# The opening of an RWKV layer: norm, keys' mix and splitting in one pipeline over eight chunks

### What is the reference?

```python
hn = rms_norm(h, mix_norm[layer])              # over 1024 features of each of 272 tokens

def rwkv7_time_mix(h, mu, w_r, w_k, w_v, ...):
    xx = jnp.pad(h, ((0, 0), (1, 0), (0, 0)))[:, :L] - h     # token in front minus this token
    xr, xw, xk, xv, xa, xg = [h + xx * mu[i] for i in range(6)]
    r = xr @ w_r
    k = xk @ w_k
    v = xv @ w_v
    ...
```

### Which lines change?

VectorE multiplies a chunk of the norm and mixes the keys of the chunk before in the same loop. The keys' mix is now `(1 - mu) * h + mu * h_in_front`: ScalarE makes the second term shifted by one token, VectorE adds the first. The difference to the token in front, which the five other mixes still need, is taken later, in the loop over the key projection's weight blocks. ScalarE's table load for the sigmoid comes after the loop and no longer before it. In the norms that are given a weight block to split (the one here and the one that ends the first block), the eighth sum and its square come ahead of the second half of the first block's split. Column 0 of the shifted tile is set to zero.

```diff
@@ -537,10 +537,9 @@
                     square(k)
                 act_split_half(act, first, 0, 0)
                 act_split_half(act, first, 1, 0)
-                for k in range(4, 7):
+                for k in range(4, 8):
                     square(k)
                 act_split_half(act, first, 0, 1)
-                square(7)
                 act_split_half(act, first, 1, 1)
             act_rstd(act, use, n)
 
@@ -560,21 +559,22 @@
             nc.vector.tensor_scalar(RS[:, 0, 0:n], PS[:, bank, 0:n], 1.0 / count, EPS, ALU.mult, ALU.add)\
                 .then_inc(mean_ready, 1)
 
-        def dve_norm(dve, use, x, n, gain, dest, bank=0, add=None, first=None):
+        def dve_norm(dve, use, x, n, gain, dest, bank=0, add=None, first=None, multiply=True):
             if add:
                 for k in range(4):
                     add(k)
                 if first is not None:
                     dve_split_half(dve, first, 0, 0)
                     dve_split_half(dve, first, 1, 0)
-                for k in range(4, 7):
+                for k in range(4, 8):
                     add(k)
                 if first is not None:
                     dve_split_half(dve, first, 0, 1)
-                add(7)
             dve_mean(dve, use, n, bank)
             if first is not None:
                 dve_split_half(dve, first, 1, 1)
+            if not multiply:
+                return
             dve.wait_ge(rstd_ready, use + 1)
             for k in range(KC):
                 nc.vector.scalar_tensor_tensor(out=dest[:, k, 0:n], in0=x[:, k], scalar=gain[:, k:k + 1],
@@ -2506,9 +2506,10 @@
         GN = [arena(8192, KC, TC), RS.rearrange("p a b -> p (a b)")[:, 0:KC * TC].rearrange("p (k t) -> p k t", k=KC)]
         EC = sb("chunk_decay", [P, KC, len(R_WIDTHS)])
         MU1 = sb("one_minus_k_a", [P, KC])
+        KEPT_MU = sb("one_minus_key_mix", [P, KC])
 
         rs = {k: sem("rwkv_" + k) for k in (
-            "lora_act", "lora_products", "lora_loaded", "mixed", "kv_taken", "r_taken", "decay_taken", "gate_taken",
+            "lora_act", "lora_products", "lora_loaded", "shifted", "mixed", "kv_taken", "r_taken", "decay_taken", "gate_taken",
             "factor", "sq", "ssum", "ssum_taken", "sroot", "cum", "ex", "bonus_sum", "keys_ready", "packed", "decayed",
             "grams", "gram_taken", "turned", "turned_taken",
             "ax_ready", "ax_taken", "xax_ready", "x_new", "xaxt_ready", "xt_new",
@@ -2596,10 +2597,17 @@
                 if k % 4 == 3:
                     mm.then_inc(rs["bonus_sum"], 1)
 
-        def act_rwkv_in(act):
+
+        def act_rwkv_in(act, norm):
             block, _ = BLOCKS["mix_in", 1]
+            for k in range(KC + 1):
+                if k < KC:
+                    act.wait_ge(normed_ready, KC * NORMED[norm] + k + 1)
+                    nc.scalar.activation(XS[:, k, 1:S2], H[:, k, 0:S2 - 1], ACT.Copy, scale=vec("mu", 2 * KC + k, 1)).then_inc(rs["shifted"], 1)
+                if k:
+                    act.wait_ge(rs["mixed"], k)
+                    nc.scalar.activation(RV[0][0][:, k - 1], XS[:, k - 1], ACT.Copy).then_inc(act_high, 1)
             act.preload_act_table(ACT.Sigmoid)
-            act_parts(act, ("r", 0), XS, RV[0][0], rs["mixed"], 0)
             for i in range(KC):
                 act_split(act, block + i + SPLIT)
                 act.wait_ge(blocks_done, block + i + 1)
@@ -2652,7 +2660,7 @@
                 if i == 14:
                     nc.scalar.activation(EX_PREV[:, :, 1:S2], AC[:, :, 0:S2 - 1], ACT.Exp, scale=-DECAY).then_inc(rs["ex"], 1)
 
-        def dve_rwkv_in(dve):
+        def dve_rwkv_in(dve, norm):
             block, _ = BLOCKS["mix_in", 1]
             high, low = zip(*RV)
 
@@ -2672,16 +2680,27 @@
                                                op0=ALU.mult, op1=ALU.mult).then_inc(rs["r_taken"], 1)
 
             dve_chain.later(nc.vector.tensor_scalar(MU1[:, :], vec("k_a"), -1.0, 1.0, ALU.mult, ALU.add))
+            dve_chain.later(nc.vector.tensor_scalar(KEPT_MU[:, :], vec("mu", 2 * KC, KC), -1.0, 1.0, ALU.mult, ALU.add))
+            dve_chain.later(nc.vector.memset(LT[:, 2], 0.0))
+            dve_chain.later(nc.vector.memset(XS[:, :, 0:1], 0.0))
+            dve_chain.settle()
+            dve.wait_ge(rstd_ready, norm + 1)
+            gain = vec("mix_g", KC, KC)
+            for k in range(KC + 2):
+                if k < KC:
+                    nc.vector.scalar_tensor_tensor(out=H[:, k], in0=X[:, k], scalar=gain[:, k:k + 1], in1=RS[:, 2],
+                                                   op0=ALU.mult, op1=ALU.mult).then_inc(normed_ready, 1)
+                if 1 <= k <= KC:
+                    dve.wait_ge(rs["shifted"], k)
+                    nc.vector.scalar_tensor_tensor(out=XS[:, k - 1], in0=H[:, k - 1], scalar=KEPT_MU[:, k - 1:k], in1=XS[:, k - 1],
+                                                   op0=ALU.mult, op1=ALU.add).then_inc(rs["mixed"], 1)
+                if k >= 2:
+                    low_part(0, k - 2)
+            dve.wait_ge(normed_ready, KC * (NORMED[norm] + 1))
             dve_chain.later(nc.vector.tensor_scalar(SQ[:, :, 0:1], H[:, :, 0:1], -1.0, None, ALU.mult))
-            dve_chain.later(nc.vector.memset(LT[:, 2], 0.0))
-            for k in range(KC):
-                dve_chain(nc.vector.tensor_tensor(SQ[:, k, 1:S2], H[:, k, 0:S2 - 1], H[:, k, 1:S2], ALU.subtract))
-                variant(2, XS, k)
-                if k:
-                    low_part(0, k - 1)
-            low_part(0, KC - 1)
             for i in range(KC):
                 dve_split(dve, block + i + SPLIT)
+                dve_chain(nc.vector.tensor_tensor(SQ[:, i, 1:S2], H[:, i, 0:S2 - 1], H[:, i, 1:S2], ALU.subtract))
                 for j, dest in ((1, XW), (4, XA_), (5, XG)):
                     variant(j, dest, i)
             for j, job in ((3, 1), (0, 2)):
@@ -3275,7 +3294,7 @@
                             act_mix_out(act, 0)
                         else:
                             act_norm(act, norm - 1, X[:, :, :], S2, BLOCKS["mix_in", l][0])
-                            act_rwkv_in(act)
+                            act_rwkv_in(act, norm - 1)
                             act_rwkv_scan(act)
                             act_mix_out(act, 1)
                 act_norm(act, norm, XA, S1)
@@ -3305,8 +3324,8 @@
                             dve_mix_out(dve, 0, X, S2)
                             add = lambda u: dve_mix_add(dve, 0, X, S2, u) if u >= KC - SPLIT else None
                         else:
-                            dve_norm(dve, norm - 1, X, S2, vec("mix_g", KC, KC), H, FFN_OUT[2][0], add, BLOCKS["mix_in", 1][0])
-                            dve_rwkv_in(dve)
+                            dve_norm(dve, norm - 1, X, S2, vec("mix_g", KC, KC), H, FFN_OUT[2][0], add, BLOCKS["mix_in", 1][0], multiply=False)
+                            dve_rwkv_in(dve, norm - 1)
                             dve_rwkv_scan(dve)
                             dve_mix_out(dve, 1, XA, S1)
                             add = lambda u: dve_mix_add(dve, 1, XA, S1, u) if u >= KC - SPLIT else None
```

### What did one profiled run look like?

One profiled execution on the slowest core, in us unless ns is written; L12 is line 12 of the kernel. 1 busy time (PEld: TensorE's weight loads), 2 busy tenths in 40 slices (PEclk: granted clock), 3 DMA queues, 4 the chain that ended last, 5 costly groups with the idle time before them and its releaser, 6 DMA issues.

```text
span 1920.4 us, 46598 instructions
## 1 busy us (share of the span) xinstructions
PE 1828.5 (95%) x18074; PEld 1745.8 (91%) x18074; DVE 1283.1 (67%) x2614; ACT 1032.3 (54%) x2038; POOL 25.5 (1%) x20
## 2 busy tenths in 40 slices
PE   7999999999999999999999999999989978899998
PEld 7999989999989999988899999999976967799998
DVE  6788677678676665586566664766466755657764
ACT  7656646656645555555465554655445734245553
POOL 0110000110000000000000000000000000000000
PEclk9999999999999999999999999999989979999999
DMA  7455555445554555533145556555542410035663
GB/s 246 145 179 168 164 163 174 149 144 164 154 176 123 180 171 178 170 102 98 56 120 158 174 171 180 164 174 174 176 159 79 128 46 4 4 102 184 186 186 121
DMA packets 75965, 278.08 MB, mean 145 GB/s; under 512 B 8496, under 2 KB 9904, under 8 KB 75312
## 3 DMA queue, kind: packets, MB, share of 16 engines
q1 hardware_dynamic: 75824, 276.05, 46.6%
HBM read 274.96 MB, written 1.05 MB: 144 GB/s over the span
## 4 chain that ended last, share of the span: by engine, by line
PE 80%; DVE 11%; ACT 5%; issue 3%; DMA 1%; SPq 0%; DVEq 0%; ACTq 0%
PE psum L414 23%; PE psum L416 22%; PE psum L415 22%; DVE weights_low L379 3%; ACT weights_high L371 2%; PE psum L2884 1%; DMA weight_ring<-weights_in 1%; PE psum L2551 1%; PE psum L1139 1%; PE psum L725 1%; PE psum L2803 1%; PE psum L2783 1%; PE psum L2861 1%; PE psum L746 1%; PE psum L2878 1%
## 5 line engine op out<-in xcount | busy, mean ns | idle before, releaser
L379 DVE TENSOR_TENSOR weights_low<-weight_ring,weights_high 128x512 fp32r<-128x512 f32 x984 | 664.4, 693 | 465.1 <-ACT weights_high L371 454.9
L371 ACT ACTIVATE weights_high<-weight_ring 128x512 fp32r<-128x512 f32 x984 | 606.6, 628 | 541.8 <-PE psum L416 540.3
L414 PE MATMUL psum<-ffn_normed_high,weights_high 128*128 128x272 f32 (+1 forms) x1408 | 405.5, 288 | 4.0 <-DVE weights_low L379 2.6
L416 PE MATMUL psum<-ffn_normed_high,weights_low 128*128 128x272 f32 (+1 forms) x1408 | 404.1, 287 | 0.0
L415 PE MATMUL psum<-ffn_normed_low,weights_high 128*128 128x272 f32 (+1 forms) x1408 | 404.0, 287 | 0.0
L414 PE MATMUL psum<-first_normed_high,weights_high 128*128 128x256 f32 x1024 | 297.4, 290 | 11.4 <-DVE first_normed_low L433 7.1
L415 PE MATMUL psum<-first_normed_low,weights_high 128*128 128x256 f32 x1024 | 286.5, 280 | 0.0
L416 PE MATMUL psum<-first_normed_high,weights_low 128*128 128x256 f32 x1024 | 286.4, 280 | 0.0
L414 PEld LDWEIGHTS psum<-ffn_normed_high,weights_high 128*128 128x128 f32 x1408 | 265.4, 188 | 7.1 <-issue 6.9
L416 PEld LDWEIGHTS psum<-ffn_normed_high,weights_low 128*128 128x128 f32 x1408 | 265.4, 188 | 0.0
L415 PEld LDWEIGHTS psum<-ffn_normed_low,weights_high 128*128 128x128 f32 x1408 | 264.9, 188 | 0.1
(11 more groups left out here) (462 smaller groups left out, 3125.5 us busy)
## 6 DMA issues: line engine op xcount, KB each, us to landing
weight_ring<-weights_in SPq DMA_DIRECT2D x507, 512.0 KB, 3.6
arena<-first_in SPq DMA_DIRECT2D x1, 2176.0 KB, 9.9
consts<-const_in SPq DMA_DIRECT2D x1, 1895.0 KB, 7.6
arena<-vec_in SPq DMA_DIRECT2D x1, 1536.0 KB, 10.5
arena<-vec_in SPq DMA_DIRECT2D x1, 1152.0 KB, 5.9
residual<-x_in SPq DMA_DIRECT2D x2, 544.0 KB, 5.0
out<-normed SPq DMA_DIRECT2D x4, 256.0 KB, 2.4
weight_ring<-weights_in SPq DMA_DIRECT2D x2, 256.0 KB, 5.2
```

What stands on the lines that cost most here:

```text
L371: nc.scalar.activation(WH[:, n % SPLIT, half], W[:, n % RING, half], ACT.Copy).then_inc(weights_high, 1)
L379: nc.vector.tensor_tensor(WL[:, n % SPLIT, half], W[:, n % RING, half], WH[:, n % SPLIT, half].bitcast(F32), ALU.subtract).then_inc(weight ...
L414: nc.tensor.matmul(psum, WH[:, s, cols], high, start=start, stop=False)
L416: return nc.tensor.matmul(psum, WL[:, s, cols], high, start=False, stop=stop)
```

### How long did it take before?

| what | before |
|---|---|
| time, median of 3 runs (lowest to highest) | 1924.0 us (1921.66 to 1926.27) |
| the profiled execution: its time, its span | 1922.16 us, 1920.4 us |
| busy: TensorE, VectorE, ScalarE | 95%, 67%, 54% of the span |
| shares of the chain that ended last: TensorE, VectorE, ScalarE, issue | 80%, 11%, 5%, 3% |
| last of the eight sums of squares ahead of the RWKV layer starts | 1416.53 us |
| multiplication of the norm starts | 1418.69 us |
| TensorE starts the products of the last key chunk | 1432.21 us |
| granted TensorE clock in 1408 to 1432 us | 0.75 |

### Did it help?

The kernel needs nearly the same time, 0.24% less.

| what | before | after |
|---|---|---|
| time, median of all timed runs | 1925.0 us (1921.66 to 1928.95, 14 runs) | 1920.37 us (1915.52 to 1924.5, 14 runs) |
| ratio to before, 95% interval | | 0.9976 (0.9967 to 0.9985) |
| the profiled execution's span | 1920.4 us | 1916.9 us |

The time falls by 4.6 us, 0.24%. A gain of 4 us in 1900 hides easily in the profile's shares, so it is read between landmarks that both traces have. The first is VectorE's first add of the feed-forward output to the residual ahead of this norm ("first add"); the second is TensorE's first low-rank product, which follows the eight key blocks. The way between them is called the stretch here.

The account below looks back on a forecast made before the run. VectorE, not TensorE, was taken to set the end between the last feed-forward product and last key chunk; 3.7 us from its loop plus 0.45 us from the eighth sum, about 4.2 us, gave 1919.8 us, range 1915.8 to 1922.3.

Parts of the forecast that it names:

- VectorE sets the end here, and its work is additive: Between last feed-forward product and last key chunk, TensorE mostly waits; VectorE's work, 1.20 us a chunk after, sets the end.
- 9.75 for 13.5 us, 3.7 us less: From the norm's start to the last low part: eight chunks give 9.6 us, ScalarE waits 0.15, instead of 13.5.
- The waits for ScalarE in the first and last chunk: In VectorE's loop over key chunks: waits at its two ends add about 0.15 us to 9.6 us.
- the sum of 4.2 us: Whole gain, passed on to the end: 3.7 us from the chunk loop plus 0.45 us from the reordered eighth sum.
- The eighth sum moved ahead of a split: At the norm ahead of the keys: sums end about 0.6 us earlier; four small constants leave some 0.45 us.
- the other norm with this order: The other reordered norm: TensorE bounds its sums, sixteen in 3.47 us, so nothing is gained there.
- The difference hides in the loop over weight blocks: Loop over weight blocks: the difference adds 0.42 us a turn but should hide in VectorE's 0.50 us wait for ScalarE.
- The table load falls into a wait: ScalarE's table load, moved by the change, was claimed to fall into a wait too.
- The way to the other side: Loop over weight blocks: full VectorE lags and starves TensorE, giving back the 4.2 us and 2 more: 1926 us.
- If the clock falls later or less, up to 2 us more: TensorE's idle time shrinks; if its clock falls later or less, up to 2 us more are gained.

Follow-up runs that it names:

- the two filled kernels: Kernels before and after, each with products of constants that nobody reads where TensorE waits: 1919.84 us (ratio 0.9976) and 1916.70 us (ratio 0.9957).

### Why was the prediction right, point by point?

The main cause of the gain is that VectorE, on which TensorE waited for one chunk of keys after another (for the first seven of eight before, the first six after), has less to do until the last low part is made. With TensorE kept busy in both kernels, so that its clock stood at 1.00 throughout, the stretch from the first residual add to the first low-rank product took 46.74 us before the change and 42.37 us with it: 4.37 us, all of it ahead of the last low part. The two times, 1919.84 and 1916.70 us, agree with that but don't measure it sharply. The forecast was 4.2 us less and a time of 1919.8 us; measured were 4.6 us less and 1920.37 us.

- **VectorE sets the end here, and its work is additive.** Right as far as TensorE waits on it; behind the last chunk for which it waits (the seventh before, the sixth after) TensorE's own rate at half clock takes over. The forecast was 1.20 us a chunk; the trace has 1.18 us (0.41 + 0.41 + 0.35). With the eight subtractions put back in the loop, a turn took 1.53 us and the last low part came 2.53 us later; the kernel took 1921.55 us.
- **9.75 for 13.5 us, 3.7 us less.** Right in kind, 0.3 us short in size. The 13.5 us counted to the end of the seventh low part; the eighth ends 14.05 us behind the norm's start before, 10.01 us after, which is 4.04 us. The waits for ScalarE in the first and last chunk, put at 0.15 us, measured 0.27 us ahead of the first mix and 0.23 us ahead of the last low part. The forecast for this part fell short by 0.3 us and that for the eighth sum was 0.13 us too large; that the sum of 4.2 us came so near to the 4.36 us of the profiled path is in part that they offset each other.
- **It is the pipeline that gains?** The forecast didn't say so, but the change invites it. With norm and mix in separate loops, and the same instructions, the last low part ended 9.92 us behind the norm's start against 10.01 us in the pipeline. What pays is the work and the waits taken off VectorE ahead of the last low part. Of the 4.04 us, 2.53 us came back with the eight subtractions. About 0.9 us is the wait of each mix for its difference, 0.12 us a chunk, which went because ScalarE now makes the share of the token in front. The constants that stood behind the norm took 0.44 us there and cost 0.13 us ahead of it; the forecast had them in its 13.5 us without naming what their move is worth.
- **The eighth sum moved ahead of a split: 0.6 us at the mean, 0.45 us at the norm's start.** 0.45 us at the mean and 0.32 us at the norm's start; alone, that order shortened the stretch by 0.4 us. TensorE's sums run back to back and end the wait, as was said. At the other norm with this order nothing moved by more than 0.14 us.
- **The difference hides in the loop over weight blocks.** Right. VectorE's wait of 0.50 us a turn is gone, the turn is still 3.03 us, and TensorE has no gap among the key blocks. The way to the other side, that VectorE would starve TensorE, didn't happen.
- **The table load falls into a wait.** Right. It now lies behind ScalarE's last high part, from 1428.43 to 1429.71 us; VectorE waited 1.41 us for the split behind it, and TensorE, which had its products of the first blocks to do, not at all. The Trainium skill, "ScalarE: Activation LUTs", section "What ACT_TABLE_LOAD costs", states about 1283 ns for such a load; the trace agrees, with 1.28 us. The section adds about 1380 ns for a drain; that does not show here, as ScalarE's next instruction starts at 1429.73 us, 0.02 us behind the load.
- **If the clock falls later or less, up to 2 us more.** It did so in the profiled run: half clock for 10.3 us and not 17, which gave 1.28 us behind the last low part. But it can't be counted on. The same loop with the old order of the sum had its half clock for over 13 us, until 4.4 us behind the last low part, and got nothing back in the stretch; its time, 1919.47 us, was all the same no higher than with the new order. That the profiled stretches differ by 5.6 us and the medians by 4.6 us fits this, though the medians' interval, 2.9 to 6.4 us, holds both.

On the clock the traces say this: it fell to half while TensorE stood idle between the sums and the first key chunk, and rose again during its work. The Trainium skill, "TensorE: Matmul & The Clock Gate", section "Part 1: The HAM clock gate", puts it so: "the default state is throttled, and activity releases the throttle". The traces agree; in the two filled kernels, where TensorE had only short gaps, it didn't fall. The same section warns that one and the same kernel shows another count of slow products from run to run. No kernel was profiled here twice, but two kernels with the same loop, differing by 0.4 us ahead of it, regained the full clock 8.5 and 11.5 us after their first key product.

### What carries over to other kernels?

Where one engine's work sets a time, count its instructions, and its waits for its own results, up to the last thing that the next engine needs. Here, moving the eight subtractions behind that point into a wait that the trace shows paid 2.53 us of their 2.8 us, and putting norm and mix in one loop or in two made no difference (10.01 and 9.92 us). Read a gain of a few microseconds between landmarks of the two traces, since the rest of the span wanders by as much: in the eight profiled kernels the first add came at 1406.9 to 1413.0 us, and the way behind the first low-rank product took 461.6 to 465.5 us. And count to the last piece, not to the last but one.

### What did the runs show of the hardware?

- The full clock came back 5.3 us (separate loops), 8.5 us (after), 11.5 us (old order with the new loop, and difference put back), 12.2 us (before) and 12.4 us (order alone) after the first key product. In the kernel before TensorE worked with short waits for each chunk until 1432.21 us, at a granted clock of 0.50.
- What the half clock costs follows its length behind the last low part: 23.8 us to the low-rank products where it lasted 4.3 to 4.6 us, 22.9 where 2.3, 22.5 where 1.4, 21.9 where 0.3. That is about 0.5 us for each microsecond.
- In the steady turns ScalarE's share of a chunk, a shifted multiplication and a copy, hides beside VectorE's 1.18 us: ScalarE still waited 0.34 us for VectorE in each turn.
- Where a VectorE instruction read what the one just ahead of it wrote, it started 0.47 us behind it (the kernel before, a mix behind its difference); where it did not, 0.35 us (the kernel after, a norm multiplication behind a low part). Both are a SCALAR_TENSOR_TENSOR behind a TENSOR_TENSOR on 271 or 272 columns in float32.
